# RWKV-7 scan: one 128-row product per head for the output and one for the state update

**Profiler page.** The page is one execution under the profiler, slowest core; times in us unless marked ns, Lnnn a source line. Parts: engine busy times, 40 slices in busy tenths (PEclk is TensorE's granted clock), DMA queues, the critical chain, the costliest instruction groups (busy, mean ns, idle before and its releaser), DMA issues. The chain is left out here.

```text
span 2243.0 us, 38706 instructions
## 1 busy us (share of the span) xinstructions
PE 2044.1 (91%) x16787; PEld 1683.7 (75%) x16787; DVE 1366.9 (61%) x1287; ACT 786.2 (35%) x858; POOL 275.6 (12%) x135
## 2 busy tenths in 40 slices
PE   7679999999899989966677799989999999999997
PEld 3258888888678876656666688778888888888886
DVE  3465666665438547758888678366565656554444
ACT  1231112113062225524433365344343434333333
POOL 0242213123104214301000020000000000000000
PEclk9589999999899999988999899999999999999998
DMA  9989888886264368977444287535555555555552
GB/s 327 349 273 335 309 310 301 310 316 193 90 170 106 85 186 262 302 194 189 86 88 88 52 205 269 204 120 188 187 187 187 187 188 188 185 206 188 191 199 98
DMA packets 406153, 454.18 MB, mean 202 GB/s; under 512 B 107551, under 2 KB 356751, under 8 KB 388735
## 3 DMA queue, kind: packets, MB, share of 16 engines
q1 hardware_dynamic: 398400, 441.04, 62.0%
q10 hardware_dynamic: 7614, 11.10, 1.3%
HBM read 413.89 MB, written 38.22 MB: 202 GB/s over the span
## 5 line engine op out<-in xcount | busy, mean ns | idle before, releaser
L215 DVE TENSOR_TENSOR f_w_lo<-t_w_raw,f_w_hi 128x2048 fp32r<-128x2048 f32 x132 | 302.2, 2290 | 308.1 <-ACT f_w_hi L209 308.1
L270 PE MATMUL pf<-h,f_w_hi 128*128 128x512 f32 x1320 | 463.9, 395 | 0.0
L209 ACT ACTIVATE f_w_hi<-t_w_raw 128x2048 fp32r<-128x2048 f32 x132 | 253.2, 1918 | 446.8 <-PE pf L270 283.6
L269 PE MATMUL pf<-h,f_w_lo 128*128 128x256 f32 x1320 | 367.4, 278 | 0.3 <-DVE h L2603 0.3
L270 PEld LDWEIGHTS pf<-h,f_w_hi 128*128 128x128 f32 x1320 | 247.6, 188 | 54.3
L269 PEld LDWEIGHTS pf<-h,f_w_lo 128*128 128x128 f32 x1320 | 248.3, 188 | 4.6 <-DVE h L2603 0.6
L209 ACT ACTIVATE p_w_hi<-h_w_raw 128x2048 fp32r<-128x2048 f32 (+1 forms) x52 | 96.4, 1901 | 340.6 <-DVE stage L726 252.2
L261 PE MATMUL p_in<-h,p_w_lo 128*128 128x512 f32 (+1 forms) x512 | 199.3, 389 | 0.0
L259 PE MATMUL p_in<-h,p_w_hi 128*128 128x512 f32 (+1 forms) x512 | 199.3, 389 | 0.0
L260 PE MATMUL p_in<-h,p_w_hi 128*128 128x512 f32 (+1 forms) x512 | 199.3, 389 | 0.0
L2799 PE MATMUL d_out<-f_w_hi,hid 128*128 128x512 f32 x704 | 178.7, 394 | 6.2 <-DVE f_w_lo L215 6.2
(11 more groups left out here) (417 smaller groups left out, 3362.9 us busy)
## 6 DMA issues: line engine op xcount, KB each, us to landing
h_of_x<-in_ada_w SPq DMA_DIRECT2D x64, 1024.0 KB, 5.1
h_w_raw<-in_w_in SPq DMA_DIRECT2D x51, 1024.0 KB, 7.5
t_w_raw<-in_ffn_w_gate SPq DMA_DIRECT2D x44, 1024.0 KB, 5.1
t_w_raw<-in_ffn_w_up SPq DMA_DIRECT2D x44, 1024.0 KB, 5.1
t_w_raw<-in_ffn_w_down SPq DMA_DIRECT2D x44, 1024.0 KB, 4.9
h_w_raw<-in_ada_w SPq DMA_DIRECT2D x32, 1024.0 KB, 8.8
gate_w<-in_w_in SPq DMA_DIRECT2D x32, 1024.0 KB, 6.2
t_w_raw<-in_w_out SPq DMA_DIRECT2D x16, 1024.0 KB, 5.7
```

Source lines behind the costliest of these rows:

```text
L209: act.activation(self.hi[:, m % self.S, 0:w], self.raw[:, s, 0:w], ACT.Copy)\
L215: eng.tensor_tensor(self.lo[:, m % self.S, 0:w], self.raw[:, s, 0:w], b32(self.hi[:, m % self.S, 0:w]), ALU.subtract)\
L269: pe.matmul(hi, wl, x[:, 0, k, :], start=False, stop=False)
L270: return pe.matmul(both, wh, x[:, :, k, :], start=False, stop=last)
```

**Timings so far.**

- time, median of 3 runs (lowest, highest): 2241.44 us (2238.55, 2246.93)
- span of the profiled execution: 2243.0 us
- TensorE matmul busy, instructions: 2044.1 us (91%), 16787
- VectorE busy: 1366.9 us (61%)
- ScalarE busy: 786.2 us (35%)
- scan, eight context half steps and eight latent ones: about 1010 to 1277 us of the span

**Reference program.**

```
def rwkv7_scan(r, w, k, v, kk, a, s0, reverse, want_out):
    ...
    def step(s, inp):
        w_t, k_t, v_t, kk_t, a_t = inp[:5]
        sa = jnp.einsum('bhvk,bhk->bhv', s, kk_t)
        s = (s * w_t[:, :, None, :] - sa[..., None] * (kk_t * a_t)[:, :, None, :]
             + v_t[..., None] * k_t[:, :, None, :])
        if not want_out:
            return s, None
        return s, jnp.einsum('bhvk,bhk->bhv', s, inp[5])

    s, ys = lax.scan(step, s0, xs, reverse=reverse)
    return s, (jnp.moveaxis(ys, 0, 1) if want_out else None)
```

**Modification.** The values u and v of a head now lie in one tensor `uv`, one on each partition half, and so do the transposed s1 and s2 (`st12`) and the scores r1 and r2 (`r12`). Output and state are one product of 128 rows per head each. To get there the earlier store writes v of each pair of heads at its neighbour's place and exchanges s1 and s2 for odd pairs; the copies of v and u by ScalarE are two instructions of 64 partitions instead of one of 128; the two copies of the transposed s1 and s2 become one of 1024 elements; r2 is formed with r1 (128 result rows) instead of with t2; the decay gets a DMA of its own and s1, s2 one each.

```diff
-                    sp.dma_start(shared_d.rearrange("p (a j) t -> p a j t", a=2)[:, :, j, :], sh[:, j % 3])\
+                    apart = PAIRS + 1 - 2 * b
+                    sp.dma_start(shared_d[:, j:j + apart + 1:apart, :], sh[:, j % 3])\
...
-                        for n in ("q1", "b", "s2tr"):
+                        sp.wait_ge(sm("b", d), c)
+                    sp.dma_start(ld[d][:], dir_d[d, :, 0:U8, at:at + C]).then_inc(sm("in", d), 16)
+                    if c:
+                        for n in ("q1", "strn"):
                             sp.wait_ge(sm(n, d), c)
-                    sp.dma_start(ldr[d][:].rearrange("p a u t -> p (a u) t"), dir_d[d, :, :, at:at + C])\
-                      .then_inc(sm("in", d), 16)
+                    for n in range(2):
+                        sp.dma_start(s12[d][:, :, n, :], dir_d[d, :, U8 + U8 * n:2 * U8 + U8 * n, at:at + C])\
+                          .then_inc(sm("in_s12", d), 16)
...
                 def scores3(c, d):
                     if latent(c):
-                        dve.wait_ge(sm("r1s", d), c - 3)
-                        dve.tensor_tensor(quads(r1[d][:]), narrow(pb[d]), mask(INCL, d), ALU.mult)\
-                           .then_inc(sm("r1", d), 1)
+                        dve.wait_ge(sm("r12s", d), c - 3)
+                        dve.tensor_tensor(r12[d][:], whole(pb[d]), masks[:, d, INCL, :].unsqueeze(1)
+                                          .broadcast_to([P, 2 * U8, C]), ALU.mult).then_inc(sm("r12", d), 1)
...
                 def tokens(c, d):
                     act.wait_ge(sm("vtr", d), c + 1)
-                    act.activation(quads(vt[d][:]), narrow(pb[d]), ACT.Copy).then_inc(sm("vt", d), 1)
+                    for b in range(2):
+                        act.activation(own_blocks(uv[d], b)[HEAD[1 - b]].rearrange("p h u c -> p u h c"),
+                                       pb[d][HEAD[1 - b], 0:BANK].rearrange("p (u h c) -> p u h c", h=2, c=C), ACT.Copy).then_inc(sm("vt", d), 1)
 
                 def flips(c, d):
-                    act.wait_ge(sm("s1tr", d), c + 1)
-                    act.activation(quads(s1t[d][:]), narrow(pa[d]), ACT.Copy).then_inc(sm("s1t", d), 1)
-
-                def flips2(c, d):
-                    act.wait_ge(sm("s2tr", d), c + 1)
-                    act.activation(quads(s2t[d][:]), narrow(pb[d]), ACT.Copy).then_inc(sm("s2t", d), 1)
+                    act.wait_ge(sm("strn", d), c + 1)
+                    act.activation(st12[d][:], whole(pa[d]), ACT.Copy).then_inc(sm("st12", d), 1)
...
                 def u_step(c, d):
                     act.wait_ge(sm("u", d), c + 1)
-                    act.activation(quads(u[d][:]), narrow(pa[d]), ACT.Copy).then_inc(sm("uc", d), 1)
+                    for b in range(2):
+                        act.activation(own_blocks(uv[d], b)[HEAD[b]], narrow(pa[d])[HEAD[b]], ACT.Copy).then_inc(sm("uc", d), 1)
...
                     if l == 0:
-                        pe.wait_ge(sm("s1t", d), c + 1)
+                        pe.wait_ge(sm("st12", d), c + 1)
...
                     for j, h in UNITS:
-                        pe.matmul(by_feature(pb[d], j, h), flip(vt[d], j, h), tok(r2[d], j, h), start=False, stop=False, skip_group_check=True)
-                    pe.wait_ge(sm("uc", d), c + 1)
-                    for j, h in UNITS:
-                        last = pe.matmul(by_feature(pb[d], j, h), tok(u[d], j, h), tok(r1[d], j, h), start=False, stop=True, skip_group_check=True)
+                        at = block_of(j, h)
+                        last = pe.matmul(by_feature(pb[d], j, h), uv[d][:, at, :], r12[d][:, at, :], start=False, stop=True,
+                                         skip_group_check=True)
...
-                    for four in FOURS:
-                        for j, h in four:
-                            pe.matmul(by_feature(pa[d], j, h, 1), flip(s2t[d], j, h), flip(vt[d], j, h), start=True, stop=False)
-                        for j, h in four:
-                            last = pe.matmul(by_feature(pa[d], j, h, 1), flip(s1t[d], j, h), tok(u[d], j, h), start=False, stop=True)
+                    pe.wait_ge(sm("st12", d), c + 1)
+                    pe.wait_ge(sm("uc", d), 2 * c + 2)
+                    for j, h in UNITS:
+                        last = pe.matmul(by_feature(pa[d], j, h, 1), st12[d][:, 2 * j + h, :], uv[d][:, block_of(j, h), :],
+                                         start=True, stop=True)
```

More of the change, by code:

```diff
@@ L1206, in _ @@
                         dve.wait_ge(s_u, 2 * j + d + 1)
-                        dve.tensor_tensor(dr[:, b, d, 2, :], u[:, b, d, :], kmix[:, b, :], ALU.mult).then_inc(s_kd, 1)
+                        dve.tensor_tensor(dr[:, b, d, 2 - b, :], u[:, b, d, :], kmix[:, b, :], ALU.mult).then_inc(s_kd, 1)
                     dve.wait_ge(s_kd, 2 * (j + 1))
@@ L1211, in _ @@
                         dve.wait_ge(s_bp, j - 1)
-                    dve.tensor_tensor(ks[:, b, :], dr[:, b, 0, 2, CTX:], dr[:, b, 1, 2, CTX:], ALU.add).then_inc(s_ks, 1)
+                    dve.tensor_tensor(ks[:, b, :], dr[:, b, 0, 2 - b, CTX:], dr[:, b, 1, 2 - b, CTX:], ALU.add).then_inc(s_ks, 1)
                     dve.wait_ge(s_ks, j + 1)
@@ L1221, in _ @@
                     for d in range(2):
-                        dve.scalar_tensor_tensor(out=dr[:, b, d, 1, :], in0=sg[:, b, 1, d, :], scalar=-1.0,
+                        dve.scalar_tensor_tensor(out=dr[:, b, d, 1 + b, :], in0=sg[:, b, 1, d, :], scalar=-1.0,
                                                  in1=sh[:, b3, 0, :], op0=ALU.mult, op1=ALU.mult).then_inc(s_nak, 1)
@@ L1252, in phase_rwkv_scan @@
         rc = pair_of("rc", [U8, C])
-        ldr = pair_of("ldr", [3, U8, C])
+        ld = pair_of("ld", [U8, C])
+        s12 = pair_of("s12", [U8, 2, C])
         b = pair_of("b", [U8, C])
@@ L1263, in phase_rwkv_scan @@
         xt = pair_of("xt", [U8, C])
-        t2r2 = pair_of("t2r2", [U8, 2, C])
-        t2, r2 = [[t[:, :, n, :] for t in t2r2] for n in range(2)]
-        r1 = pair_of("r1", [U8, C])
+        t2 = pair_of("t2", [U8, C])
+        r12 = pair_of("r12", [2 * U8, C])
         rhs = pair_of("rhs", [U8, C])
[L1268 to L1271, removed]
+        st12 = pair_of("st12", [2 * U8, C])
+        uv = pair_of("uv", [2 * U8, C])
         S = pair_of("S", [U8, C])
@@ L1301, in narrow, with whole, own_blocks @@
             return p[:].rearrange("p (b x) -> p b x", b=2)[:, :, at:at + BANK // 2].rearrange("p b (u c) -> p b u c", c=C)
-        def paired(p):
-            return p[:].rearrange("p (u q c) -> p u q c", q=2, c=C)
+        def whole(p):
+            return p[:].rearrange("p (n c) -> p n c", c=C)
+        def own_blocks(t, b):
+            return t[:].rearrange("p (h u b) c -> p h u b c", h=2, b=2)[:, :, :, b, :]
         def decays(d, before):
@@ L1317, in by_token, with by_other, block_of, by_block @@
             return p[HEAD[j % 2], at:at + C]
-        def by_token_pair(p, j, h, n):
-            at = h * BANK + (j // 2) * 2 * C
-            return p[HEAD[j % 2], at:at + n * C]
+        def by_other(p, j, h):
+            at = h * BANK + (j // 2) * C
+            return p[HEAD[1 - j % 2], at:at + C]
+        def block_of(j, h):
+            return U8 * h + j
+        def by_block(p, j, h):
+            return p[:, block_of(j, h) * C:block_of(j, h) * C + C]
         def placed(l):
@@ L1387, in run @@
                 go("inverse", lev)
-                go("flips2", now)
                 if not early:
@@ L1444, in prepare @@
                     dve.tensor_tensor_scan(out=flat(b[d])[:, rev], data0=keep[:],
-                                           data1=ldr[d][:, 0].rearrange("p u c -> p (u c)")[:, rev], initial=0.0,
+                                           data1=flat(ld[d])[:, rev], initial=0.0,
                                            op0=ALU.mult, op1=ALU.add).then_inc(sm("b", d), 1)
                 def prepare1(c, d):
+                    dve.wait_ge(sm("in_s12", d), c * 32 + 32)
                     dve.wait_ge(sm("es", d), c + 1)
-                    dve.tensor_tensor(ldr[d][:, 1:3], ldr[d][:, 1:3], es[d][:].unsqueeze(1).broadcast_to([P, 2, U8, C]),
+                    dve.tensor_tensor(s12[d][:], s12[d][:], es[d][:].unsqueeze(2).broadcast_to([P, U8, 2, C]),
                                       ALU.mult).then_inc(sm("s12", d), 1)
@@ L1488, in scores2 @@
                 def scores2(c, d):
[L1489 to L1493, removed]
+                    dve.wait_ge(sm("t2s", d), c + 1)
+                    dve.tensor_tensor(quads(t2[d][:]), narrow(pa[d]), mask(STRICT, d), ALU.mult).then_inc(sm("t2", d), 1)
                 def scores3(c, d):
                     if latent(c):
-                        dve.wait_ge(sm("r1s", d), c - 3)
-                        dve.tensor_tensor(quads(r1[d][:]), narrow(pb[d]), mask(INCL, d), ALU.mult)\
-                           .then_inc(sm("r1", d), 1)
+                        dve.wait_ge(sm("r12s", d), c - 3)
```

(84 more changed lines are left out.)

**Effect.** The kernel needs nearly the same time, 0.3% more.

The changed kernel takes 2248.27 us (median of 12 runs, 2236.75 to 2254.31), the kernel before 2241.79 us in the same runs (12 runs, 2238.01 to 2246.93). The ratio is 1.003, with a 95% interval of 1.0015 to 1.0044: 7 us slower, where 3 us faster was forecast. The time lies inside the forecast range (2226 to 2249), at its upper end, and the sign is wrong.

The account below looks back on a forecast made before the run. VectorE was taken to bound the scan, about 267 of 2243 us; 4 to 5 us from idle time plus 3 from shorter products, less 4 for later copies, gave about 3 us gained: 2238 us, range 2226 to 2249.

Parts of the forecast that it names:

- VectorE bounds the scan: Scan, context and latent half steps: VectorE is the bound, its work stays, and only its idle time can move.
- The 115.5 us: Context half steps of the scan: VectorE's busy time, out of 130 us, as read from the profile before.
- What is added lies on ScalarE: Scan: the change adds only ScalarE copy time, 0.59 us more each for v and u per half step.
- A 128-row product fills twice the array: Output and state groups: 0.9 us where two groups took 1.3, so 0.4 us off each.
- The 0.65 us read for a group of 64 rows: TensorE groups in the scan: best time for sixteen products of 64 rows, read from the profile.
- unexplained TensorE idle time: Scan: some 39 us without a cause the profile shows; 4 us go if it falls with the instructions.
- the decay's earlier DMA: Decay's own DMA starts earlier; no gain was counted, as nothing waited long for it.
- shorter products: Output and state in the scan: 3 us gained in the sum, and the late u about paid by them.
- ScalarE's later copies: First growing level waits about 0.5 us longer; hidden in context half steps, 4 us lost over eight latent ones.
- the late u: Scan half steps: u's copy costs 0.59 us more, about paid by the shorter products.
- The sum, a gain of 3 us: Whole kernel: 4 to 5 us from idle time, 3 us from shorter products, less 4 us for copies.
- The forecast's own way to the other side: Late copies lengthen all 16 half steps by 0.8 us, 2254 us; slower by over 0.5% had chance 0.12.

**Why the prediction was wrong.**

The main cause of the slowdown is the joint product for r1 and r2, 64 rows in and 128 result rows. Undone alone, it takes the kernel from 2248.3 to 2236.2 us, from a ratio of 1.003 to 0.9985 against before. ScalarE's split copies come second: made whole alone, they take it to 2243.3 us, a ratio of 0.9999. Without either the kernel took 2236.9 us, a ratio of 0.9964.

- *VectorE bounds the scan, its work stays, and its idle time mostly ends with a TensorE product.* Right. In the latent half steps it was busy 123.4 us of 157.5 before and 123.0 of 171.2 after, and the loss shows as waits for TensorE. The 115.5 us that the forecast read for the context half steps held 4.3 us of one instruction that ran long beside a GpSimd operation.
- *What is added lies on ScalarE.* This is the step that failed. The forecast counted fewer products and put at nothing that one group of them changed its form: r2 moved from the products of t2, where it rode as a wider moving operand, to those of r1. Sixteen products of 64 x 64 started every 14 ns per instruction (64 in 1.02 us, one load 135 ns); those of 64 rows and 128 result rows every 54 ns (32 in 1.86 us, one load 0.19 us), both at the clock of 1.00. They took 1.86 us, or 3.1 to 3.5 where the granted clock was 0.50 to 0.58. VectorE's wait for this group in eight half steps went from 2.5 to 19.5 us, and with the joint product made two it was 8.7. That a late r1 costs time was seen in the kernel before as well: with only the order of its r1 products changed, so that four in a row used the same quarter of the array, it was 0.31% slower.
- *A 128-row product fills twice the array: 0.9 us for a group, 0.4 us off output and off state each.* The 0.9 us came out, but two groups had not taken 1.3 us, so nothing was taken off. From the first load of the output group to the first of the state group it was 0.93 us before, with two groups of 64 rows, and 0.93 us in the changed kernel, with one of 128 rows, all at the clock of 1.00. The 0.65 us read for a group of 64 rows hold the tail of its last product: in the kernel before the second output group started 0.46 us behind the first.
- *About 4 of the 39 us of unexplained TensorE idle time go.* Too small: the rows of that kind add up to 13.5 us in the changed kernel, and to 16 to 22 in its variants; 704 matmul instructions went, not about 740. The rest of the change gained 8 us where the two costs were taken out. That this gain comes from those idle times, and not from the decay's earlier DMA or from how VectorE's instructions fall beside the GpSimd operation, fits the waits for S (8.3 us before, 2.5 after) and was not tested by itself. The shorter products can't be its source, as they were not shorter.
- *ScalarE's later copies cost 4 us, all in the latent half steps, the late u being paid for by shorter products.* Right in direction and nearly in size: making them whole gave back 7 us with the joint product and 5 with two, the latter not beyond the noise, and splitting them in the kernel before cost 6. The path is in part another. With the copies split in the kernel before, the context half steps took 136.6 us instead of 132.0 in the traces, so they did not hide them, and there were no shorter products to pay for u.
- *The sum, a gain of 3 us.* It had gains of 7 to 8 and a loss of 4, and it used the shorter products twice, to pay for u and as a gain of 3 us. The gains measured 8 in all and the copies 5 to 7, so without the cost of the joint product the sum would have been close: the kernel with the copies split and r1 and r2 apart is 0.15% faster than before (2236.2 us in its runs). That closeness is luck, as the 3 us of shorter products were not there and the other gains were larger than forecast. The 8 to 10 us of the joint product turned the sign. The forecast's own way to the other side, late copies alone, named the smaller of the two costs, and put it at 13 us.

The Trainium skill, "TensorEngine Tiling (Array Packing)", section "Tiling Modes", lists 64 x 128 as a form with two tiles and says that different tiles can load and multiply in parallel. By that rule neighbours on different partition halves would overlap. The run that put them so, always alternating, left the group at 1.86 us, so here the measurement differs from the page: on different halves such products took as long as in the other order.

**What to carry to other kernels.**

Count a tiled TensorE group by the form of its tiles, not by its instructions: look at the time from start to start of each form in the trace before trading two products for one. When operands are joined so that one product becomes longer, follow every producer of the joined tensor too; here the consumers saved nothing measurable a group (0.93 us before and after), while one producer took 1.86 us, 0.84 us more than the same products as two at the same clock, and the copies of u and v became two instructions each. A gain in sum can hide behind two losses, and taking out each loss alone and both together shows all three.

**What the runs showed of the hardware that was not expected.**

- Fp32 products of 64 moving columns, from start to start per instruction at a granted clock of 1.00: 14 ns for 64 rows and 64 result rows, 29 ns for 128 rows and 64 result rows (32 in 1.04 us, one load 0.14 us), 54 ns for 64 rows and 128 result rows. The order matters for the first form, which took 41 ns on average with four in a row on the same quarter of the array (32 in 1.40 us), and not for the last, which took 54 ns in either order. The last two use the same share of the array, yet one takes twice the other. Whether the wider load or the product keeps the last form apart was not told apart.
- The idle time that TensorE showed without a cause in the scan fell from 39 to 13.5 us with a tenth fewer instructions, and was 44 us in the kernel before with split copies. In the changed kernel and its variants it stayed at 13.5 to 22 us. The runs show the fall, not its mechanism.
- A copy by ScalarE took 0.59 us for 512 elements on 64 partitions, as much as on 128 (0.59 to 0.60 us).
- Four VectorE instructions ran long beside the same GpSimd operation of 4.5 to 4.8 us, in four traces: 5.54 us for a scan that takes 1.22 elsewhere, and 3.33, 3.45 and 4.25 us for a masking that takes 0.69. Each ended 0.5 to 1.1 us after the GpSimd operation, about its own usual time.
